# First tile behind two norms as (x · root + z) / root, value weights kept outside the ring, the last sum on TensorE and VectorE

## The chip, the cores and the metric

The program runs on the 8 cores of one Trainium2 chip. Each core runs the same instructions on its own slice of tokens, and no data passes between cores during the run. The metric is the device time in microseconds (us) of the slowest core, as the median of several executions.

Engine names in the profile: PE is TensorE's matmuls, PEld its weight loads, DVE is VectorE, ACT ScalarE, POOL GpSimd, SP the queue that issues most DMAs.

## The reference: what is computed

One layer of a streaming encoder, for 1024 prompt tokens and 32 decode tokens (float32):

```
h = RMSNorm(x); q|k|v|u = h @ w_in                  # 1024 -> 4 x 512
attn = 8-head attention over own chunk + 8 previous chunks (decode: 512 cached keys + 32 new)
pool = per-group map of (trailing mean over 2/4/8/16 frames - frame)
x1 = x  + RMSNorm([attn|pool] @ w_out)
x2 = x1 + RMSNorm(square(relu(RMSNorm(x1) @ w_ff1)) @ w_ff2)      # 1024 -> 4096 -> 1024
x3 = x2 + RMSNorm(sigmoid(x2 @ w_gate) * (p @ w_ple))
```

It returns x3 and the new keys, values and pooling rows.

## The kernel before, in words

Each core owns 128 prompt tokens and 4 decode tokens, 132 columns (`OWN`). It also needs the 512 prompt tokens before its own and all 32 decode tokens, for keys and values. Activations lie transposed: 128 partitions hold one eighth of the 1024 channels, and 8 such tiles (`KT`) lie side by side. `xb`, `xa`, `yg`, `xf`, `yf` are such [8 tiles x 132] tensors. Each engine has one instruction stream in program order, written out by hand, and semaphores are the only order between engines. So the order of the code of one engine is the order of its work.

**Values.** The first stage multiplies the 5 tiles of 128 key tokens by the value weights, in 8 steps k over the channels. Both factors are split into a high and a low part, and a step has three blocks of 5 matmuls: L469 (high x high), L475 (low x times high weight) and L478 (high x times low weight). At k = 0 the first two token tiles go ahead of the rest, in L460, L463 and L466. Between L469 and L475 stands `sample_values(k)` (L434), 4 narrow float32 matmuls (32 columns of weights each) for the values of the decode tokens; for the last step it stands behind L478. ScalarE makes the high parts (L774 of the weights, L777 of x), VectorE the low ones (L936, L946). The raw weights come in with DMAs into a ring of slots `w_raw`, high parts go into the neighbouring slot `w_part`, low parts into `wv_part`. Ahead of the last step stands L447, the sum of squares for the first norm.

**Keys, queries, attention.** Three matmuls per tile (L415 to L417) make the keys, again from split factors. Loads of later weights (`load`, L334) wait on `w_used`, which TensorE raises when it is done with a slot. `sample_scores` (L579) multiplies the decode queries first by the cached keys `kc`, then by the new keys `kt`, and waits ahead of both for `k_t`, the count of key halves that VectorE has put out.

**The norms.** Four times the kernel needs x + z / root, with z the product times its gain and root the square root of the mean square. TensorE sums the squares (L695) and ScalarE takes the root (L780, semaphore `norm_root`). `inverse` (L1092) is VectorE's reciprocal, in place in `rs`. `normed_sum` then multiplies a piece of tiles by `rs` (L939) and adds x (L942), for the pieces 0 | 1 | 2-3 | 4-5 | 6-7. TensorE takes up the next product (L630) when the first piece is there. Norm 0 stands ahead of FF1 (result `xg`), norm 2 ahead of the gate product (`xa`), norm 3 at the end (`xb`, the output). TensorE's embedding product (L690) stands between the sum of squares and the product that waits. In the last norm VectorE takes tiles 0 to 4 in three pieces and GpSimd tiles 5 to 7, and four DMAs store them.

## Time and profile before

| What | Value |
|---|---|
| Median of 3 runs | 270.19 us (270.13 to 273.21) |
| The profiled execution, its own time | 269.85 us |
| Its span on the slowest core (core 2) | 268.0 us (other cores 266.8 to 267.9) |
| TensorE matmul busy | 257.4 us, 96% |
| VectorE / ScalarE / GpSimd busy | 82.5 / 65.7 / 27.7 us |
| DMA | 61.87 MB, mean 231 GB/s |
| Mean granted TensorE clock, core 2 | 0.990 |

The span goes from the first to the last instruction of a core; 1.85 us of the execution's time lie outside it. Times in the rows count from the span's start. Matmuls are pipelined, so the distance between two starts is what one costs, not its length. A float32 matmul shows as two records.

### The profile page before, as it was taken

The numbers are of one execution on the slowest core, as the hardware profiler recorded it, in microseconds if no ns is written. First come the engines' busy times: TensorE is split into PE (matmuls) and PEld (weight loads), VectorE is DVE, ScalarE is ACT, GpSimd is POOL, SyncE is SP. The second block draws the span as 40 slices with busy tenths as digits, with TensorE's granted clock in tenths as the row PEclk, the third lists the DMA queues.
The fourth block names the chain that finished last, engine by engine and source line by source line (L and its number), as shares of the span: only waits on it lengthen the run. The fifth ranks groups of instructions, "written<-read, shape, count | busy, mean of one in ns | idle before, by whom it ended". The sixth has DMA issues, their size and how long they took to land.

```text
span 268.0 us, 4829 instructions; the slowest of 8 cores (266.8 to 268.0 us)
## 1 busy us (share of the span) xinstructions
PE 257.4 (96%) x2089; PEld 240.9 (90%) x2089; DVE 82.5 (31%) x181; ACT 65.7 (25%) x126; POOL 27.7 (10%) x42
## 2 busy tenths in 40 slices
PE   7999999999999999999999999999999999999980
PEld 7677779999989888998999999999999999998970
DVE  1599426015444425019114111110000000206156
ACT  5596116013314334322112111110000000003150
POOL 3153000000910000110700000000000000000003
PEclk9999999999999999999999999999999999999995
DMA  6999599985745739999999999999999994000002
GB/s 147 255 313 282 158 237 283 304 299 163 184 98 179 209 68 274 298 320 342 324 345 336 296 310 332 343 323 338 334 309 312 345 322 163 4 0 2 0 0 81
DMA packets 21956, 61.87 MB, mean 231 GB/s; under 512 B 4112, under 2 KB 6672, under 8 KB 21680
## 3 DMA queue, kind: packets, MB, share of 16 engines
q1 hardware_dynamic: 21648, 61.34, 73.2%
q8 instruction: 16, 0.26, 0.4%
q10 hardware_dynamic: 288, 0.23, 0.3%
q14 instruction: 4, 0.03, 0.0%
HBM read 60.30 MB, written 1.26 MB: 230 GB/s over the span
## 4 chain that ended last, share of the span: by engine, by line
PE 92%; DVE 3%; DMA 1%; ACT 1%; issue 0%; DVEq 0%; ACTq 0%
PE ps L630 33%; PE ps L757 21%; PE ps L508 6%; PE ps L415 4%; PE ps L475 4%; PE ps L417 4%; PE ps L416 4%; PE ps L469 4%; PE ps L478 3%; PE ps L537 2%; PE ps L567 2%; PE ps L552 1%; DMA vec<-vecs 1%; DVE rs L1092 1%; PE ps L434 1%; PE ps L695 1%
## 5 line engine op out<-in xcount | busy, mean ns | idle before, releaser
L630 PE MATMUL ps<-xg,w_raw 128*128 128x132 f32 x512 | 58.0, 276 | 0.4 <-DVE xg L942 0.4
L630 PEld LDWEIGHTS ps<-xg,w_raw 128*128 128x128 f32 x512 | 57.7, 190 | 0.6 <-DVE xg L942 0.6
L757 PE MATMUL ps<-hid,w_raw 128*128 128x132 f32 x512 | 57.8, 276 | 0.0
L757 PEld LDWEIGHTS ps<-hid,w_raw 128*128 128x128 f32 x512 | 57.7, 190 | 0.0
L415 PE MATMUL ps<-xs,w_part 128*128 128x336 f32 x64 | 21.2, 331 | 0.0
L417 PE MATMUL ps<-xs,w_part 128*128 128x336 f32 x64 | 20.3, 317 | 0.0
L416 PE MATMUL ps<-xs,w_part 128*128 128x336 f32 x64 | 20.2, 316 | 0.0
L1153 POOL TENSOR_TENSOR yg<-yg,rs 128x528 f32<-128x528 f32 (+1 forms) x3 | 3.8, 1271 | 141.9 <-DVE rs L1092 128.6
L889 ACT ACTIVATE sq<-ps 128x396 f32<-128x396 f32 (+1 forms) x8 | 3.1, 391 | 61.3 <-PE ps L757 55.4
L1126 DVE SCALAR_TENSOR_TENSOR hr<-ps,rf 128x264 f32<-128x264 f32 x16 | 6.7, 432 | 35.5 <-PE ps L630 35.3
L508 PE MATMUL ps<-xg_own,w_raw 128*128 128x132 f32 (+1 forms) x128 | 16.3, 289 | 0.0
L508 PEld LDWEIGHTS ps<-xg_own,w_raw 128*128 128x128 f32 x128 | 16.2, 190 | 0.0
L630 PE MATMUL ps<-mix,w_raw 128*128 128x132 f32 x128 | 15.8, 279 | 0.0
L910 ACT ACTIVATE hid<-hr 128x264 f32<-128x264 f32 x16 | 6.6, 423 | 37.1 <-DVE hr L1126 37.1
L774 ACT ACTIVATE w_part<-w_raw 128x512 fp32r<-128x512 f32 (+1 forms) x12 | 9.2, 767 | 25.0 <-DMA w_raw<-w_stream 23.0
L630 PEld LDWEIGHTS ps<-mix,w_raw 128*128 128x128 f32 x128 | 14.8, 190 | 0.5 <-issue 0.4
L630 PE MATMUL ps<-xa,w_raw 128*128 128x132 f32 x128 | 14.8, 278 | 0.5 <-DVE xa L942 0.5
L630 PEld LDWEIGHTS ps<-xa,w_raw 128*128 128x128 f32 x128 | 14.6, 190 | 0.7 <-DVE xa L942 0.7
L939 DVE TENSOR_TENSOR yg<-ps,vec 128x396 f32<-128x396 f32 (+1 forms) x8 | 3.3, 427 | 33.8 <-ACT sq L889 33.8
L415 PEld LDWEIGHTS ps<-xs,w_part 128*128 128x128 f32 x64 | 12.1, 188 | 0.6 <-issue 0.2
L416 PEld LDWEIGHTS ps<-xs,w_part 128*128 128x128 f32 x64 | 12.1, 188 | 0.0
L417 PEld LDWEIGHTS ps<-xs,w_part 128*128 128x128 f32 x64 | 12.0, 188 | 0.0
(124 smaller groups left out, 279.0 us busy)
## 6 DMA issues: line engine op xcount, KB each, us to landing
w_raw<-w_stream SPq DMA_DIRECT2D x97, 512.0 KB, 15.6
bias<-bias_p SPq DMA_DIRECT2D x8, 320.0 KB, 4.5
x_raw<-x_t SPq DMA_DIRECT2D x7, 346.0 KB, 10.2
kc<-cache_k SPq DMA_DIRECT2D x1, 1024.0 KB, 8.8
vc<-cache_v SPq DMA_DIRECT2D x1, 1024.0 KB, 13.3
xa<-x_t SPq DMA_DIRECT2D x1, 528.0 KB, 16.1
w_raw<-w_stream SPq DMA_DIRECT2D x2, 256.0 KB, 5.4
inv<-inv_n SPq DMA_DIRECT2D x1, 296.0 KB, 13.7
```

Of the source, the lines that this page charges most:

```text
L415: pe.matmul(out, hi, a_hi, start=first, stop=False)
L416: pe.matmul(out, hi, a_lo, start=False, stop=False)
L417: return pe.matmul(out, lo, a_hi, start=False, stop=last)
L469: pe.matmul(ps[:, t, :], xs[:, k, 0, token_tile(t)], w_hi, start=first, stop=False)
L475: pe.matmul(ps[:, t, :], xs[:, k, 1, token_tile(t)], w_hi, start=False, stop=False)
L478: mm = pe.matmul(ps[:, t, :], xs[:, k, 0, token_tile(t)], w_lo, start=False, stop=last)
L508: mm = pe.matmul(out, w[:, k, :], xg_own[:, k, col], start=(k == 0), stop=(k == KT - 1))
L630: mm = pe.matmul(out, w[:, k, :], right(k), start=(first and k == ks[0]), stop=(last and k == ks[-1]), skip_group_check=shared)
L757: mm = pe.matmul(out_at(1, m), w[:, k, :], hid[:, f, :], start=(f == 0), stop=(f == FT - 1))
L774: return act.activation(out, in_, ACT.Copy)
L910: act.activation(two(hid, p), hr[p % 2][:, :, :], ACT.Square).then_inc(hid_put, 1)
L1126: dve.scalar_tensor_tensor(out=hr[p % 2][:, :, :], in0=in_bank(HID_BANK[p % 6], 2), scalar=0.0, in1=over_tiles(rf[:, :], 2), op0=ALU.max, ...
```

## The change

Four places change.

- **Opening.** The four raw value weight tiles get a place of their own, `v_raw`, outside the ring. The low parts go where the raw weights were. All 32 matmuls of `sample_values` stand behind the last step. The high part of the first half tile is copied by VectorE (new semaphore `wv_first_high`) instead of ScalarE.
- **Decode scores.** The wait for `k_t` moves from ahead of the cached keys to ahead of the new keys.
- **First tile behind norms 0 and 2.** ScalarE writes the root into `r_root`. GpSimd makes x · root + z of tile 0 into `x_first_tile`. VectorE multiplies this by `rs` behind its reciprocal, where it multiplied and added before. The pieces after it stay.
- **The last norm.** GpSimd has no part. VectorE scales tiles 4-5, 6-7 and 0-3 and adds x for tiles 0-3. TensorE adds x and the scaled product of tiles 4 to 7 with the identity as weights, and ScalarE copies the sums out of PSUM. Three DMAs store instead of four.

```diff
-Y_PIECES, Y_POOL = ((0, 2), (2, 4), (4, 5)), (5, 8)
+Y_TENSOR, Y_VECTOR = ((4, 6), (6, 8)), ((0, 4),)
...
-    wv_part = at("wv_part", [KT, D_ATTN], ("late", o + 4 * KT * U_COLS), F32R)
+    v_raw = [at(f"v_raw{i}", [KT * P], ("late", o + 4 * KT * U_COLS + i * SLOT)) for i in range(W_K0 - W_V)]
...
+    r_root = at("r_root", [OWN], ("norm", 0))
+    x_first_tile = at("x_first_tile", [OWN], ("norm", 4 * OWN + 16))
...
-                sp.dma_start(w_raw[slot_of(r)][:, :], w_stream[r]).then_inc(raw_in[slot_of(r)], 16)
+                to = v_raw[r - W_V] if r < W_K0 else w_raw[slot_of(r)]
+                sp.dma_start(to[:, :], w_stream[r]).then_inc(raw_in[slot_of(r)], 16)
...
-            for n, (lo, hi) in enumerate(Y_PIECES):
+
+            def store_y(lo, hi):
+                sp.dma_start(y_t[:, lo:hi, :], xb[:, lo:hi, :]).then_inc(y_out, 16)
+
+            sp.wait_ge(y_copied, 1)
+            store_y(*Y_TENSOR[0])
+            for n, piece in enumerate(Y_VECTOR):
                 sp.wait_ge(y_put, n + 1)
-                sp.dma_start(y_t[:, lo:hi, :], xb[:, lo:hi, :]).then_inc(y_out, 16)
-
-            sp.wait_ge(y_out, 16 * (len(Y_PIECES) + 1))
+                store_y(*piece)
+
+            sp.wait_ge(y_out, 16 * (len(Y_TENSOR) + len(Y_VECTOR)))
...
-            def sample_values(k):
-
-                pe.wait_ge(sample_gained, k + 1)
-                for j in range(PAIRS):
-                    dims = slice(D_ATTN * (k % 2) + P * j, D_ATTN * (k % 2) + P * (j + 1))
-                    mm = pe.matmul(ps[quarter_rows(j), KEY_TILES, 0:P], xg_s[:, k, :], w_raw[slot_of(W_V + k // 2)][:, dims], start=(k == 0), stop=(k == KT - 1))
+            def sample_values(ks):
+
+                pe.wait_ge(sample_gained, ks[-1] + 1)
+                for k in ks:
+                    w = v_raw[k // 2]
+                    for j in range(PAIRS):
+                        c = D_ATTN * (k % 2) + P * j
+                        mm = pe.matmul(ps[quarter_rows(j), KEY_TILES, 0:P], xg_s[:, k, :], w[:, c:c + P], start=(k == 0), stop=(k == KT - 1))
                 return mm
...
-                w_hi, w_lo = w_part[s + 1][:, half], wv_part[:, k, :]
-
-                pe.wait_ge(wv_high, k + 1)
+                w_hi, w_lo = w_part[s + 1][:, half], w_part[s][:, half]
+
+                pe.wait_ge(wv_high if k else wv_first_high, max(k, 1))
...
-                if not last:
-                    sample_values(k)
...
-                    mm = sample_values(k)
+                    mm = sample_values(range(KT))
...
-                pe.wait_ge(k_t, 2 * PAIRS)
                 pe.wait_ge(s_max, N_HEADS - 2)
                 for lo, hi in ((0, CACHE), (CACHE, SKEYS)):
+                    if lo:
+                        pe.wait_ge(k_t, 2 * PAIRS)
...
+            pe.wait_ge(ple_put, 4)
+            for n, (lo, hi) in enumerate(Y_TENSOR):
+                pe.matmul(ps[:, Y_BANK[n], 0:(hi - lo) * OWN], ident[:, :], xa[:, lo:hi, :], start=True, stop=False)
+            for n, (lo, hi) in enumerate(Y_TENSOR):
+                pe.wait_ge(y_scaled, n + 1)
+                pe.matmul(ps[:, Y_BANK[n], 0:(hi - lo) * OWN], ident[:, :], yg[:, lo:hi, :], start=False, stop=True).then_inc(y_mm, 1)
...
-                    act.wait_ge(first_half_in if k == 0 else raw_in[slot_of(r)], 16)
-                    copy(w_part[slot_of(r) + 1][:, half], w_raw[slot_of(r)][:, half]).then_inc(wv_high, 1)
-
-                if k != 1:
+                    act.wait_ge(raw_in[slot_of(r)], 16)
+                    copy(w_part[slot_of(r) + 1][:, half], v_raw[k // 2][:, half]).then_inc(wv_high, 1)
+
+                if k > 1:
                     split_values()
...
-            norm(0, rs)
+            norm(0, r_root)
...
-            norm(2, rs)
+            norm(2, r_root)
...
-            act.wait_ge(y_put_pool, 1)
-            act.dma_start(y_t[:, slice(*Y_POOL), :], xb[:, slice(*Y_POOL), :]).then_inc(y_out, 16)
+            for n, (lo, hi) in enumerate(Y_TENSOR):
+                act.wait_ge(y_mm, n + 1)
+                copy(xb[:, lo:hi, :], in_bank(Y_BANK[n], hi - lo)).then_inc(y_copied, 1)
+            act.wait_ge(y_copied, 2)
+            act.dma_start(y_t[:, lo:hi, :], xb[:, lo:hi, :]).then_inc(y_out, 16)
...
-                    dve.wait_ge(wv_high, k + 1)
-                    sub(wv_part[:, k, :], w_raw[s][:, half], w_part[s + 1][:, half]).then_inc(wv_low, 1)
+                    dve.wait_ge(wv_high if k else wv_first_high, max(k, 1))
+                    sub(w_part[s][:, half], v_raw[k // 2][:, half], w_part[s + 1][:, half]).then_inc(wv_low, 1)
...
+                    s = slot_of(W_V)
+                    dve.wait_ge(first_half_in, 16)
+                    dve.tensor_copy(w_part[s + 1][:, 0:D_ATTN], v_raw[0][:, 0:D_ATTN]).then_inc(wv_first_high, 1)
...
+            def inverse(n, out, root):
                 dve.wait_ge(norm_root, n + 1)
-                dve.reciprocal(out[:, :], out[:, :]).then_inc(norm_inv, 1)
+                dve.reciprocal(out[:, :], root[:, :]).then_inc(norm_inv, 1)
                 dve.wait_ge(norm_inv, n + 1)
...
-            def normed_sum(out, x, y, pieces, done):
+            def normed_sum(n_norm, out, x, y, pieces, done):
 
                 nonlocal so_far
+                dve.wait_ge(first_sum, n_norm // 2 + 1)
+                mul(out[:, 0, :], x_first_tile[:, :], rs[:, :]).then_inc(done, 1)
+                pieces = pieces[1:]
                 for n, (lo, hi) in enumerate(pieces):
                     mul(y[:, lo:hi, :], y[:, lo:hi, :], over_tiles(rs[:, :], hi - lo)).then_inc(scaled, 1)
...
-            inverse(3, rs)
-            normed_sum(xb, xa, yg, Y_PIECES, y_put)
+            inverse(3, rs, rs)
+            for lo, hi in Y_TENSOR + ((0, Y_TENSOR[0][0]),):
+                mul(yg[:, lo:hi, :], yg[:, lo:hi, :], over_tiles(rs[:, :], hi - lo)).then_inc(y_scaled, 1)
+            dve.wait_ge(y_scaled, 3)
+            for lo, hi in Y_VECTOR:
+                add(xb[:, lo:hi, :], xa[:, lo:hi, :], yg[:, lo:hi, :]).then_inc(y_put, 1)
...
+            def first_tile(n, x, y):
+                pool.wait_ge(norm_root, n + 1)
+                mul(x_first_tile[:, :], x[:, 0, :], r_root[:, :]).then_inc(rooted, 1)
+                pool.wait_ge(rooted, n // 2 + 1)
+                add(x_first_tile[:, :], x_first_tile[:, :], y[:, 0, :]).then_inc(first_sum, 1)
+
+            pool.wait_ge(x_gained, 1)
+            pool.wait_ge(post_y, 1)
+            first_tile(0, xf, yf)
...
-            last = slice(*Y_POOL)
-            pool.wait_ge(post_y, 12)
-            pool.wait_ge(norm_inv, 4)
-            mul(yg[:, last, :], yg[:, last, :], over_tiles(rs[:, :], Y_POOL[1] - Y_POOL[0])).then_inc(y_scaled_pool, 1)
-            pool.wait_ge(y_scaled_pool, 1)
-            add(xb[:, last, :], xa[:, last, :], yg[:, last, :]).then_inc(y_put_pool, 1)
+            pool.wait_ge(x1_put, 2)
+            pool.wait_ge(post_y, 5)
+            first_tile(2, xb, yg)
```

TensorE in the opening: one whole value step (the second, k = 1) before. `sample_gained`, `x_low`, `wv_low`, `x_high` and `wv_high` count the operands that VectorE and ScalarE have made.

```order
L478 MATMUL ps<-wv_part,xs 128x512 x2
L469 MATMUL ps<-w_part_74,xs 128x512 [waits x_high,wv_high]
L469 MATMUL ps<-w_part_74,xs 128x512 x4
L434 MATMUL ps<-w_raw_49,xg_s 32x128 [waits sample_gained]
L434 MATMUL ps<-w_raw_49,xg_s 32x128 x3
L475 MATMUL ps<-w_part_74,xs 128x512 [waits x_low]
L475 MATMUL ps<-w_part_74,xs 128x512 x4
L478 MATMUL ps<-wv_part,xs 128x512 [waits wv_low]
L478 MATMUL ps<-wv_part,xs 128x512 x4
```

And the same step after; L483, L487 and L490 are the lines that were L469, L475 and L478:

```order
L483 MATMUL ps<-w_part_74,xs 128x512 [waits x_high,wv_high]
L483 MATMUL ps<-w_part_74,xs 128x512 x4
L487 MATMUL ps<-w_part_74,xs 128x512 [waits x_low]
L487 MATMUL ps<-w_part_74,xs 128x512 x4
L490 MATMUL ps<-w_part_73,xs 128x512 [waits wv_low]
L490 MATMUL ps<-w_part_73,xs 128x512 x4
```

The decode matmuls have left every step. They stand behind the last block of the last step, ahead of the first key matmul:

```order
L490 MATMUL ps<-w_part_79,xs 128x512 [waits wv_low]
L490 MATMUL ps<-w_part_79,xs 128x512 x4
L448 MATMUL ps<-v_raw_95,xg_s 32x128 [waits sample_gained]
L448 MATMUL ps<-v_raw_95,xg_s 32x128 x7
L448 MATMUL ps<-v_raw_96,xg_s 32x128 x8
L448 MATMUL ps<-v_raw_97,xg_s 32x128 x8
L448 MATMUL ps<-v_raw_98,xg_s 32x128 x8
L427 MATMUL ps<-xs,w_part_74 128x336 [waits in_root,wk_low]
```

So they moved from inside the steps to one run of 32 in front of the keys (`v_raw_95` to `v_raw_98` are the four raw value weight tiles).

VectorE behind norm 0, before, from the reciprocal on:

```order
L1092 RECIPROCAL rs<-rs 128x132 [waits norm_root,x_gained,post_y]
L939 TENSOR_TENSOR yf<-yf,rs 128x132 [waits norm_inv]
L942 TENSOR_TENSOR xg<-xf,yf 128x132 [waits scaled]
L939 TENSOR_TENSOR yf<-yf,rs 128x132
L939 TENSOR_TENSOR yf<-yf,rs 128x264
L942 TENSOR_TENSOR xg<-xf,yf 128x132 [waits scaled]
L939 TENSOR_TENSOR yf<-yf,rs 128x264
```

And after, where the wait for GpSimd's `first_sum` is new:

```order
L1118 RECIPROCAL rs<-r_root 128x132 [waits norm_root,x_gained,post_y]
L962 TENSOR_TENSOR xg<-x_first_tile,rs 128x132 [waits first_sum,norm_inv]
L962 TENSOR_TENSOR yf<-yf,rs 128x132
L965 TENSOR_TENSOR xg<-xf,yf 128x132 [waits scaled]
L962 TENSOR_TENSOR yf<-yf,rs 128x264 x2
L965 TENSOR_TENSOR xg<-xf,yf 128x264 [waits scaled]
```

GpSimd at the same place, before:

```order
L1198 TENSOR_TENSOR diff<-diff,u_ext 128x4x128
L1153 TENSOR_TENSOR xf<-xa,vec 128x1056 [waits pv_mm,xa_in,gains_made]
L1153 TENSOR_TENSOR yg<-yg,rs 128x528 [waits norm_inv,post_y]
L1150 TENSOR_TENSOR xb<-xa,yg 128x528 [waits x1_scaled]
L1153 TENSOR_TENSOR yg<-yg,rs 128x528
L1150 TENSOR_TENSOR xb<-xa,yg 128x528 [waits x1_scaled]
```

And after:

```order
L1231 TENSOR_TENSOR diff<-diff,u_ext 128x4x128
L1186 TENSOR_TENSOR xf<-xa,vec 128x1056 [waits pv_mm,xa_in,gains_made]
L1186 TENSOR_TENSOR x_first_tile<-xf,r_root 128x132 [waits norm_root,post_y,x_gained]
L1183 TENSOR_TENSOR x_first_tile<-x_first_tile,yf 128x132 [waits rooted]
L1186 TENSOR_TENSOR yg<-yg,rs 128x528 [waits norm_inv,post_y]
L1183 TENSOR_TENSOR xb<-xa,yg 128x528 [waits x1_scaled]
```

One multiplication takes the place of one multiplication and one addition on VectorE, and two small GpSimd operations are new. At norm 2 the same happens with `xb` and `yg`, at the end of GpSimd's stream.

VectorE in the last norm, before:

```order
L1092 RECIPROCAL rs<-rs 128x132 [waits norm_root,post_y]
L939 TENSOR_TENSOR yg<-yg,rs 128x264 [waits norm_inv]
L942 TENSOR_TENSOR xb<-xa,yg 128x264 [waits scaled]
L939 TENSOR_TENSOR yg<-yg,rs 128x264
L939 TENSOR_TENSOR yg<-yg,rs 128x132
L942 TENSOR_TENSOR xb<-xa,yg 128x264 [waits scaled]
L942 TENSOR_TENSOR xb<-xa,yg 128x132 [waits scaled]
```

And after:

```order
L1118 RECIPROCAL rs<-rs 128x132 [waits norm_root,post_y]
L962 TENSOR_TENSOR yg<-yg,rs 128x264 [waits norm_inv]
L962 TENSOR_TENSOR yg<-yg,rs 128x264
L962 TENSOR_TENSOR yg<-yg,rs 128x528
L965 TENSOR_TENSOR xb<-xa,yg 128x528 [waits y_scaled]
```

TensorE's last matmuls after (before, the third L708 row of these was its last):

```order
L643 MATMUL ps<-xa,w_raw_58 128x132 x7
L708 MATMUL ps<-sq,ones 128x132 [waits post_sq,norm_root]
L708 MATMUL ps<-sq_sums,ones 128x132 [waits post_sum]
L708 MATMUL ps<-sq,ones 128x132 [waits last_sq]
L786 MATMUL ps<-xa,ident 128x264 [waits ple_put]
L786 MATMUL ps<-xa,ident 128x264
L789 MATMUL ps<-yg,ident 128x264 [waits y_scaled] x2
```

The sum of tiles 4 to 7 moved from VectorE and GpSimd to TensorE, and its way out to ScalarE.

## Rows read from the trace of the kernel before

**Rows 1.** The page: busy time by engine; the chain that ended last, by line.
```profile
PE 257.4 (96%) x2089; PEld 240.9 (90%) x2089; DVE 82.5 (31%) x181; ACT 65.7 (25%) x126; POOL 27.7 (10%) x42
...
PE ps L630 33%; PE ps L757 21%; PE ps L508 6%; PE ps L415 4%; PE ps L475 4%; PE ps L417 4%; PE ps L416 4%; PE ps L469 4%; PE ps L478 3%; PE ps L537 2%; PE ps L567 2%; PE ps L552 1%; DMA vec<-vecs 1%; DVE rs L1092 1%; PE ps L434 1%; PE ps L695 1%
```
**Rows 2.** Timeline of TensorE's matmuls, one value step: start, length (us), engine, line, count.
```profile
23.89 1.32 PE L469 MATMUL ps<-w_part,xs 128*128 128x512 f32 x5
25.14 0.42 PE L434 MATMUL ps<-w_raw,xg_s 128*32 128x128 f32 x8
25.50 1.43 PE L475 MATMUL ps<-w_part,xs 128*128 128x512 f32 x5
26.77 1.32 PE L478 MATMUL ps<-wv_part,xs 128*128 128x512 f32 x5
27.93 0.39 PE L469 MATMUL ps<-w_part,xs 128*128 128x512 f32 x1
```
**Rows 3.** The same view where the decode values are weighed (32 narrow records).
```profile
105.01 1.08 PE L604 MATMUL ps<-vc,pts 128*32 128x128 f32 x32
```
**Rows 4.** Timeline of the opening; in brackets the idle time before and its releaser.
```profile
5.16 0.51 ACT L777 ACTIVATE xs<-x_raw,vec 128x276 fp32r<-128x276 f32 x1
...
5.82 1.19 PE L460 MATMUL ps<-w_part,xs 128*128 128x512 f32 x2 [0.61 <-ACT xs L777]
...
8.51 1.48 PE L469 MATMUL ps<-w_part,xs 128*128 128x512 f32 x3
...
12.79 0.87 ACT L777 ACTIVATE xs<-x_raw,vec 128x692 fp32r<-128x692 f32 x1 [0.39 <-DMA x_raw<-x_t]
...
15.82 1.34 PE L469 MATMUL ps<-w_part,xs 128*128 128x512 f32 x5
```
**Rows 5.** Timeline at the second pair's key weights.
```profile
60.45 1.23 DVE L936 TENSOR_TENSOR w_part<-w_raw,w_part 128x1024 fp32r<-128x1024 f32 x1 [3.69 <-ACT w_part L774]
...
64.55 0.19 PEld L415 LDWEIGHTS ps<-xs,w_part 128*128 128x128 f32 x1
```
**Rows 6.** Timeline at the decode scores.
```profile
97.51 1.06 PE L579 MATMUL ps<-kc,q_s 128*32 128x512 f32 x8 [0.26 <-DVE kt L939]
```
**Rows 7.** Timeline at two norms: ahead of FF1, and ahead of the gate.
```profile
122.96 0.37 ACT L780 ACTIVATE rs<-ps,eps 128x132 f32<-128x132 f32 x1 [0.58 <-PE ps L695]
...
123.46 0.98 DVE L1092 RECIPROCAL rs<-rs 128x132 f32<-128x132 f32 x1 [0.24 <-ACT rs L780]
...
124.81 0.30 DVE L942 TENSOR_TENSOR xg<-xf,yf 128x132 f32<-128x132 f32 x1
...
125.16 10.05 PE L630 MATMUL ps<-xg,w_raw 128*128 128x132 f32 x87 [0.43 <-DVE xg L942]
...
244.20 14.76 PE L630 MATMUL ps<-xa,w_raw 128*128 128x132 f32 x128 [0.46 <-DVE xa L942]
```
**Rows 8.** Timeline: GpSimd's last running sum and a VectorE reciprocal at the same time.
```profile
69.68 0.51 POOL L1150 TENSOR_TENSOR run<-run 128x149 f32<-128x149 f32 x1
69.98 0.17 DVE L1037 RECIPROCAL inv_sum<-row_sum 128x1 f32<-128x1 f32 x1 [0.24 <-ACT prob L838]
```
**Rows 9.** Timeline of the end; a store's landing; a stretch with the granted clock (PEclk).
```profile
123.86 0.39 ACT L774 ACTIVATE ple<-ps 128x264 f32<-128x264 f32 x1 [0.53 <-PE ps L690]
...
245.16 0.43 DVE L942 TENSOR_TENSOR xa<-xb,yg 128x264 f32<-128x264 f32 x1
...
262.27 1.20 POOL L1153 TENSOR_TENSOR yg<-yg,rs 128x396 f32<-128x396 f32 x1 [128.59 <-DVE rs L1092]
...
262.63 1.13 DVE L942 TENSOR_TENSOR xb<-xa,yg 128x264 f32<-128x264 f32 x1
...
263.79 2.58 SPq L406 DMA_DIRECT2D y_t<-xb  x3
...
y_t<-xb SPq DMA_DIRECT2D x2, 132.0 KB, 1.8
...
262.50:263.00 0.50, 0.00 (x0) 0.00 (x0) 0.47 (x2) 0.00 (x0) 0.50 (x1) 0.58 0.00 0
```

22 lines of the change are left out of this document (12 added, 10 removed).

## The prediction

> **What bounds the kernel now.** I read the page first: TensorE is busy 257.4 of 268.0 us, and the chain that ended last runs almost wholly through its matmul lines [rows 1]. So an edit is worth what it takes from TensorE's own stream, from one of its few waits, or from the tail in which it has nothing to do. Then I read the timeline at the four places of the change. In the opening the distances between the starts of TensorE's blocks say what the decode matmuls cost inside a step [rows 2], and a similar run of narrow matmuls says what they cost in one piece [rows 3]. The feeding engines' rows say whether TensorE would catch up with them [rows 4, 5]. At the decode scores and the two norms the brackets show TensorE's wait [rows 6, 7]. At the end I look at what VectorE and GpSimd do to each other [rows 9]. The profiled execution took 269.85 us, of which 268.04 are the span. The median of the runs is 270.19, 0.34 more. I sum against the former and add 0.34.
>
> **Opening, decode matmuls: the largest term.** From the start of L478 to the next step's L469 it is 27.93 - 26.77 = 1.16 us for 5 matmuls. From L469 to L434 it is 1.25, from L434 to L475 0.36 and from L475 to L478 1.27 [rows 2]. So the decode block costs 0.36 itself, and 0.09 + 0.11 for the change of form on either side, together 0.56. Seven of the eight blocks leave the steps: 7 x 0.56 = 3.9 us off. They come back behind the last step, where one block stood already and the change of form is paid already. In rows 3, 32 records (four such blocks) go from 105.01 to about 106.02, so one is 0.25. Seven more cost 1.8. Net 3.9 - 1.8 = **2.1 us off**. If each costs 0.36 in the run too, 2.5 come back and 1.4 is left; at 0.22 (the pure pitch without the run's ends, an estimate from the same rows) it is 2.4.
>
> This holds only if TensorE is not waiting for the split operands. It is tight at the start: step k = 2 begins at 15.82, and its x high part is there at 12.79 + 0.87 = 13.66 [rows 4]. With two decode blocks fewer and the gain below TensorE comes to it at about 14.6, one us behind it. Later steps need less than they are given: a step will take 3 x 1.16 = 3.5 us, and nothing on TensorE's side of rows 2 is a wait. The sum of squares and the loads that wait for `w_used` come earlier with TensorE. The last weights' release is later in its step, by the longer run, but still earlier in time. Further on, the second pair's key weights are split at 61.68, and their first use is at 64.55 [rows 5]. Even if the loads did not move, 2.9 us of margin cover the shift.
>
> **Opening, first half tile.** ScalarE's x high part starts at 5.16, behind its own copy of the weights, and TensorE starts at 5.82, having waited for it [rows 4]. With the copy on VectorE x starts when it has landed; I take 0.25 us earlier, bounds 0 and 0.5. TensorE's pace there is slow: L469's first three matmuls take 1.48 us together where five take 1.34 at 15.82, so they start some 0.43 apart and not 0.23 [rows 2, 4]. If the pace doubles at the same moment as before, 0.25 us of early start buy half a matmul, **0.1 us**.
>
> **Decode scores.** L579 waits 0.26 us for VectorE's key half [rows 6]; the cached half no longer needs it, and the new half comes up most of that row's 1.06 us later, when it is there. **0.25 us off**, bounds 0 and 0.3.
>
> **First tile behind two norms.** TensorE idles 0.43 and 0.46 us ahead of FF1 and of the gate product [rows 7]. These are the caps of the gain. The root is there at 123.33, VectorE's reciprocal runs from 123.46 to 124.44, the sum of tile 0 follows from 124.81 to 125.11, and TensorE starts at 125.16. GpSimd's two operations of 132 elements: the nearest row is 0.51 for 149 [rows 8], so 0.47 each. They start at about 123.47 and end with one hand-over of 0.08 at 124.49. VectorE then needs 0.1 to hear of it, multiplies (0.30) and is done at 124.9, 0.2 earlier than now. So GpSimd, not the reciprocal, ends last, by less than 0.1. The later pieces shift by the addition that is gone and are there in time ahead of FF1; at the gate, where TensorE goes through a piece of one tile in 0.7 us, I leave 0.05 for them. **0.2 + 0.15 us off**, bounds 0.8 off and (rival B) 1.6 on. GpSimd has no work queued behind these, and ScalarE none more.
>
> **The end.** Now VectorE and GpSimd start together. VectorE's sum of 264 elements at 262.63 takes 1.13 us where the same shape took 0.43 at 245.16 [rows 9]: it stands until GpSimd's multiplication ends at 263.47. The last store is issued until 263.79 + 2.58 = 266.37 and the span ends 1.7 later. After the change VectorE is alone. From 262.17, a tenth ahead of GpSimd's 262.27, it multiplies 264, 264 and 528 elements and adds 528. The elements are as many as six operations of 264; at 0.43 less some 0.07 of overlap each, an estimate, that is 2.15 us, up to 264.3. Its store, issued at once, lands 1.8 us later by the 132 KB row and perhaps 0.3 more for 264 KB; with 0.4 us of closing the span ends at 266.8. Beside it TensorE needs 0.45 us for a matmul of 264 columns (twice 132) from 262.7, and ScalarE copies 264 elements in 0.39: these two paths end at 263.8 and 264.3, so they are level with VectorE. Three stores in half a us share the engines, for which I leave 0.25. 268.04 - 267.05 = **1.0 us off**. At worst TensorE runs at half pace: in 262.5 to 263 the granted clock is 0.58, thus it falls from 2.4 to 1.2 GHz there [rows 9], 3.5 us behind the gate product's end at 258.96 [rows 7] with only a few sums between. Then the second copy is ready at 265.2, and 0.5 is left of the gain. The early matmuls with `xa` keep TensorE at work some 0.9 us longer, so I expect the fall behind the first of the two.
>
> What the Trainium skill says on that, beside the sum: "TensorE: Matmul & The Clock Gate", section "What's actually happening", says that the array is at half rate by default and that only activity releases it. It speaks against work given to an idle TensorE. By it both last matmuls could be slow and the end would be worth 0.5; by the trace's row the first still finds the full clock.
>
> **The sum.** 2.1 + 0.1 + 0.25 + 0.35 + 1.0 = 3.8 us. 269.85 - 3.8 = 266.05, and with 0.34 **266.4 us**, 1.4% below the median. A difference of about 2%, 5.4 us, is what a measurement of this kernel can tell from none.
>
> **Rivals.**
>
> A. The decode matmuls were filler, and a wait for x takes their place. For: x arrives by DMA, ScalarE waited 0.39 us for it at k = 2, and TensorE is only 2.2 us behind x there (15.82 against 13.66 [rows 4]). The change takes 1.2 of these by then, so any engine or DMA that comes 1 us later than before is seen. Against: x came at its own pace, and nothing in the change delays it. If 1.5 us are lost so, the time is 267.9; if all 3.9 are, 270.3. 8%, nearly all of it on the former.
>
> B. GpSimd and the reciprocal shut each other out, as the sums at the end did. For: GpSimd and VectorE start within 0.02 us of each other at both norms. Then either GpSimd waits until 124.44 and TensorE starts 0.8 later than now, or the reciprocal waits as long. Against: in rows 8 a reciprocal of one element starts at 69.98 and runs its 0.17 while GpSimd's sum, 69.68 to 70.19, is not done; but one element is little evidence for 132. Price: 2 x 0.8 + 0.35 = 1.95, so 268.3. 10%.
>
> By the skill's page "SBUF — State Buffer", section "SBUF: two separate sides", GpSimd shares its port pair as an exclusive lock with VectorE operations that read two SBUF tensors or run in a two-port mode. The end of this trace agrees, 1.13 against 0.43 us. A reciprocal reads one tensor; if it ran in the two-port mode, the page's rule would give 268.3.
>
> C. Slower: the pace of TensorE doubles later. At the slow pace a step costs 15 x (0.43 - 0.23) = 3.0 us more. Now it doubles between the L469 block at 8.51 and the one at 15.82 [rows 4], a stretch from which two decode blocks go. If it came three steps later, the change would end at 266.4 + 9 = 275.4; it decides from a delay of 3.8 / 0.47 = 8 us (at the slow pace 0.47 of each us is lost). Against: TensorE works through from its first block with fewer gaps than before. 3%.
>
> D. More than I count: the run at 0.22 a block, the full 0.43 and 0.46 at the norms, the end at 1.3, 0.5 in the start: 2.4 + 0.5 + 0.3 + 0.85 + 1.3 = 5.35, so 264.8. At or past it 8%.
>
> **How the numbers follow.** The forecast holds 71%, and its own terms spread it from 265.3 to 267.4. A 8%, B 10%, C 3%, D 8%. The range 264.9 to 268.3 takes in the forecast, B, most of A and the inner part of D. Only D passes 264.8, so faster by over 2%: 9%. Only C passes 275.6, hardly: 2%. Within 2%: 89%.
>
> **What the changed profile would show.** Value steps 3.5 us apart instead of 4.04; 32 decode matmuls in one run of about 2.0 us; the first key matmul 2.2 us earlier; no wait ahead of the cached keys; `first_sum` ending VectorE's wait by 0.1 us and TensorE's idle time near 0.25 at both norms; no VectorE sum over 0.8 us at the end and the last store issued some 2.2 us behind the reciprocal's end. I would be wrong if a wait for `x_high` or `x_low` appears in the steps, if the reciprocal takes over 1 us or GpSimd's pair over 1.2, or if the last copy out of PSUM comes after VectorE's sum.

## The result, and the profile after

The changed kernel took 266.95 us (median) against 270.16 us of the kernel before on the same chip: ratio 0.9876, 95% interval 0.984 to 0.9913. In some executions, whatever the kernel, two or more cores of a die show a lower granted clock (0.81 to 0.90) and take some 8% longer or more; those, one of the six here, are left out of the ratios and of every count below, and the other five took 266.76 to 267.67 us. The forecast was 266.4. The profiled execution took 266.94 us, its span 264.9, against 269.85 and 268.04.

The page of the changed kernel, busy time by engine and the chain that ended last, by line (to be read beside [rows 1]):

```profile
PE 256.4 (97%) x2097; PEld 242.0 (91%) x2097; DVE 81.5 (31%) x178; ACT 65.9 (25%) x127; POOL 27.1 (10%) x44
...
PE ps L643 33%; PE ps L770 22%; PE ps L520 6%; DMA x_raw<-x_t 4%; PE ps L427 4%; PE ps L429 4%; PE ps L428 4%; PE ps L483 3%; PE ps L487 3%; PE ps L490 3%; PE ps L549 2%; PE ps L579 2%; PE ps L564 2%; PE ps L708 1%; PE ps L448 1%; DVE yg L962 1%
```

TensorE is as full as before, with one new entry: a transfer of x holds 4% of the chain. It stands in the opening. The opening on core 1, the slowest, in the timeline: TensorE, then ScalarE (L483 is the first of three matmul lines of a value step, L794 ScalarE's copy of the raw weights):

```profile
8.72 0.86 PE L490 MATMUL ps<-w_part,xs 128*128 128x512 f32 x3
...
10.50 0.63 ACT L794 ACTIVATE w_part<-v_raw 128x512 fp32r<-128x512 f32 x1 [0.82 <-DMA v_raw<-w_stream]
...
11.18 1.44 PE L483 MATMUL ps<-w_part,xs 128*128 128x512 f32 x5 [1.60 <-ACT w_part L794]
...
14.22 0.87 ACT L797 ACTIVATE xs<-x_raw,vec 128x692 fp32r<-128x692 f32 x1 [0.23 <-DMA x_raw<-x_t]
...
15.23 0.47 PE L483 MATMUL ps<-w_part,xs 128*128 128x512 f32 x1 [0.32 <-ACT xs L797]
...
23.43 1.33 PE L487 MATMUL ps<-w_part,xs 128*128 128x512 f32 x5
24.59 1.32 PE L490 MATMUL ps<-w_part,xs 128*128 128x512 f32 x5
...
26.91 1.33 PE L487 MATMUL ps<-w_part,xs 128*128 128x512 f32 x5
...
37.44 1.95 PE L448 MATMUL ps<-v_raw,xg_s 128*32 128x128 f32 x64
39.32 0.42 PE L427 MATMUL ps<-xs,w_part 128*128 128x336 f32 x1
```

The steps are 26.91 - 23.43 = 3.48 us apart, not 4.04 [rows 2], and the 64 decode records stand in one run. But TensorE is done with step 0 at 9.6 and idles until 11.18. It waits for ScalarE's copy, which begins at 10.50, when the second half of the first weight tile has landed. Step 2 waits once more, for x. So on this core the transfers set the start. On every other core TensorE waits there too, though not always for this landing: on cores 0, 2, 3 and 6 ScalarE went from its copy of x straight to this copy, the half tile was there already, and step 1 began 0.74 to 0.92 us behind its landing, not 0.70 or 0.71. The wait was there before the change. The kernel before, core 5, TensorE and ScalarE at the same place:

```profile
10.86 0.63 ACT L774 ACTIVATE w_part<-w_raw 128x512 fp32r<-128x512 f32 x1 [0.42 <-DMA w_raw<-w_stream]
...
11.54 1.42 PE L469 MATMUL ps<-w_part,xs 128*128 128x512 f32 x5 [1.10 <-ACT w_part L774]
```

In the profile of before the distance from the last matmul start of step 0 to the first of step 1 was 0.79, 1.80, 0.23, 0.98, 1.13, 1.49, 0.23 and 1.30 us on cores 0 to 7; 0.23 is the plain pace. Only cores 2 and 6 did not wait, and the page, and so every row read ahead of the prediction, is of core 2.

The decode scores (for [rows 6]) and the two norms (for [rows 7]), core 1, timeline:

```profile
95.42 1.06 PE L592 MATMUL ps<-kc,q_s 128*32 128x512 f32 x8
96.30 0.24 PE L592 MATMUL ps<-kt,q_s 128*32 128x32 f32 x8
...
120.87 0.37 ACT L800 ACTIVATE r_root<-ps,eps 128x132 f32<-128x132 f32 x1 [0.58 <-PE ps L708]
...
121.37 0.98 DVE L1118 RECIPROCAL rs<-r_root 128x132 f32<-128x132 f32 x1 [0.24 <-ACT r_root L800]
...
121.41 0.46 POOL L1186 TENSOR_TENSOR x_first_tile<-xf,r_root 128x132 f32<-128x132 f32 x1 [8.50 <-ACT r_root L800]
121.95 0.46 POOL L1183 TENSOR_TENSOR x_first_tile<-x_first_tile,yf 128x132 f32<-128x132 f32 x1
...
122.52 0.30 DVE L962 TENSOR_TENSOR xg<-x_first_tile,rs 128x132 f32<-128x132 f32 x1 [0.17 <-POOL x_first_tile L1183]
...
122.87 0.94 PE L643 MATMUL ps<-xg,w_raw 128*128 128x132 f32 x6 [0.23 <-DVE xg L962]
...
241.74 2.96 PE L643 MATMUL ps<-xa,w_raw 128*128 128x132 f32 x22 [0.29 <-DVE xa L962]
```

No wait is left ahead of the cached keys; g2_lump below, which keeps the old place of the wait, has its 0.26 us on this core again. At the norm the reciprocal takes its 0.98 us while GpSimd's two operations take 0.46 each, from 121.41 to 122.41, beside it. TensorE's idle time falls from 0.43 to 0.23, at the gate from 0.46 to 0.29. The end (for [rows 9]) on core 1, the issues by size, and a stretch with the granted clock in its fourth column of numbers:

```profile
258.82 0.98 DVE L1118 RECIPROCAL rs<-rs 128x132 f32<-128x132 f32 x1 [1.01 <-ACT rs L800]
259.83 1.40 DVE L962 TENSOR_TENSOR yg<-yg,rs 128x264 f32<-128x264 f32 x3
...
260.32 1.16 PE L789 MATMUL ps<-yg,ident 128*128 128x264 f32 x4 [1.28 <-DVE yg L962]
261.07 0.84 ACT L794 ACTIVATE xb<-ps 128x264 f32<-128x264 f32 x2 [2.35 <-PE ps L789]
261.26 0.71 DVE L965 TENSOR_TENSOR xb<-xa,yg 128x528 f32<-128x528 f32 x1
```

```profile
y_t<-xb SPq DMA_DIRECT2D x1, 264.0 KB, 2.5
y_t<-xb SPq DMA_DIRECT2D x1, 132.0 KB, 1.8
```

```profile
261.00:262.00 1.00, 0.48 (x3) 1.00 0.00 0
262.00:264.90 2.90, 0.00 (x0) 0.60 0.52 187
```

VectorE's four operations run from 259.83 to 261.97, 2.14 us, and none stands behind GpSimd. The granted clock is 1.00, the 2.4 GHz level, until both last matmuls are done.

To set the luck of single cores aside the stretches are compared by the median over the eight cores of each profile (us). The end counts from the start of the last reciprocal:

| stretch | before | after | change | forecast |
|---|---|---|---|---|
| landing of the second half weight tile | 10.31 | 9.69 | -0.62 | 0 |
| from there to the first key matmul (shortest of the cores) | 30.09 | 28.28 | -1.81 | -2.2 |
| first key matmul to decode scores | 56.43 | 56.10 | -0.33 | -0.25 |
| scores to FF1 | 27.65 | 27.45 | -0.20 | -0.20 |
| FF1 to gate product | 119.04 | 118.88 | -0.16 | -0.15, the gate product with it |
| gate product to the last reciprocal | 16.96 | 17.08 | +0.12 | |
| last reciprocal to the end | 6.92 | 6.05 | -0.87 | -1.0 |

Without the first line they make 3.25 us, and the medians of the runs differ by 270.16 - 266.95 = 3.21. That they agree so closely is partly chance, as the interval of the ratio goes from 2.4 to 4.3 us. The landing moves by itself: it spread from 9.26 to 10.84 over the cores before and from 9.16 to 10.48 after, and its median was 9.4 to 9.7 in every later profile in which the loads ahead of it were the same. All of those kernels have the raw weights outside the ring, so by this alone the place of the weights could be what helps. The other executions of the kernel before speak against it. The span of the median core was 267.0 us on average in 44 of them and 267.5 in the profiled one, so the profiled execution was one of the longer draws. In the five executions of the changed kernel the same figure is 264.0, so 3.0 us less. And e1_steps, which has the weights outside the ring, gains on its median core no more than its other stretches explain (below).

### The profile page after: what moved, and what is told of

The parts are those of the page before. It is cut to its first block, busy times and chain, and to the rows that moved or that the text cites. A ratio compares the mean times of both kernels' runs of the same rounds, so it can differ in the third digit from the quotient of the medians.

```text
span 264.9 us, 4846 instructions; the slowest of 8 cores (263.2 to 264.9 us)
## 1 busy us (share of the span) xinstructions
PE 256.4 (97%) x2097; PEld 242.0 (91%) x2097; DVE 81.5 (31%) x178; ACT 65.9 (25%) x127; POOL 27.1 (10%) x44
## 4 chain that ended last, share of the span: by engine, by line
PE 90%; DMA 4%; DVE 1%; ACT 1%; SPq 1%; POOL 1%; issue 0%; POOLq 0%; DVEq 0%; ACTq 0%
PE ps L643 33%; PE ps L770 22%; PE ps L520 6%; DMA x_raw<-x_t 4%; PE ps L427 4%; PE ps L429 4%; PE ps L428 4%; PE ps L483 3%; PE ps L487 3%; PE ps L490 3%; PE ps L549 2%; PE ps L579 2%; PE ps L564 2%; PE ps L708 1%; PE ps L448 1%; DVE yg L962 1%
## 5 line engine op out<-in xcount | busy, mean ns | idle before, releaser
L483 PE MATMUL ps<-w_part,xs 128*128 128x512 f32 x38 | 10.6, 408 | 1.9 <-ACT w_part L794 1.6
```

What stands on the lines that cost most here:

```text
L483: pe.matmul(ps[:, t, :], xs[:, k, 0, token_tile(t)], w_hi, start=first, stop=False)
```

## The experiments

Theory: the second half weight tile's landing sets the start of step 1, so what the change takes from TensorE ahead of it buys nothing. Rival: TensorE's own work sets the pace from its first matmul. The kernels whose labels start with the same letter ran on one chip together with the kernel before, and their ratios are to that. The column "from the landing" is the time from the landing of the second half weight tile to the first key matmul, shortest and median of the cores. The last column has the span of the median core, averaged over all executions (their number in brackets), less that of the kernel before on the same chip. It varies by about 0.2 us from one execution to the next, much less than the slowest core.

| kernel | ratio to before, 95% interval | profiled execution | from the landing | last reciprocal to end | median core against before |
|---|---|---|---|---|---|
| before | 1 | 269.85 | 30.09, 30.10 | 6.92 | 0 |
| after | 0.9876 (0.984 to 0.9913) | 266.94 | 28.28, 28.48 | 6.05 | -3.0 (5), before on other chips |
| e1_steps | 0.9967 (0.9926 to 1.0008) | 268.19 | 30.06, 30.10 | 6.16 | -1.5 (7) |
| e2_first | 0.9888 (0.9828 to 0.9947) | 269.16 | 28.28, 28.45 | 6.04 | -3.2 (4) |
| e3_norms | 0.9869 (0.983 to 0.9908) | 266.30 | 28.25, 28.41 | 6.07 | -3.1 (5) |
| e4_end | 0.9902 (0.9862 to 0.9941) | 267.73 | 28.27, 28.36 | 7.21 | -2.4 (7) |
| f1_fill | 0.9849 (0.9788 to 0.991) | 266.87 | 28.06, 28.20 | 6.13 | -3.3 (4) |
| f2_late | 0.9964 (0.9938 to 0.9991) | 268.54 | 28.27, 28.29 | 6.04 | -1.5 (12) |
| f3_halves | 0.9869 (0.9826 to 0.9912) | 267.03 | 28.27, 28.42 | 6.12 | -3.3 (6) |
| f4_stores | 0.9862 (0.982 to 0.9904) | 266.55 | 28.28, 28.40 | 6.13 | -3.2 (6) |
| g2_lump | 0.9926 (0.9903 to 0.995) | 268.20 | 28.34, 28.44 | 6.91 | -2.1 (4) |
| g3_busy | 0.9948 (0.9918 to 0.9977) | 267.72 | 28.24, 28.28 | 6.12 | -2.2 (10) |
| g1_warm | 0.9918 (0.9861 to 0.9976) | 266.28 | 28.06, 28.24 | 6.05 | -3.6 (5) |
| g4_warm | 0.9868 (0.9844 to 0.9891) | 266.27 | 28.24, 28.41 | 6.13 | -3.4 (3) |

**e1_steps: the changed kernel, the decode blocks in every step again.**

```diff
+                if not last:
+                    sample_values([k])
                 pe.wait_ge(x_low, k + 1)
...
-                    mm = sample_values(range(KT))
+                    mm = sample_values([k])
```

> The changed kernel with the decode matmuls back inside every value step (raw weights stay outside the ring). Theory: from step 1 on TensorE is its own bound, and before step 1 it waits for the second half of the first weight tile, so block 0 is filler there. Six blocks come back at 0.56 us and the run of 32 shrinks from 1.95 to 0.36: 6 x 0.56 - 1.59 = 1.8 us longer than the changed kernel, steps 4.04 us apart, start of step 1 unchanged against the landing of that half tile. Rival (the prediction's count): block 0 costs 0.56 as well, 2.3 us longer. Second rival: placing the raw weights outside the ring is what helps; then nothing changes here.

From the landing it is 30.06 us again, the 30.09 of before. So taking the decode blocks out of the steps is the opening's whole gain, 1.8 us of the 3.2, and the place of the raw weights alone gives none of it. The median core agrees: it lies 1.5 us below before in this run and 3.1 or 3.2 in e2_first and e3_norms on the same chip. The stretches behind the first key matmul make some 1.4 of the 1.5, which leaves nothing for an earlier landing.

**e2_first: ScalarE copies the first half tile again, and VectorE does not.**

```diff
-                if k > 1:
+                if k != 1:
                     split_values()
...
-                    dve.tensor_copy(w_part[s + 1][:, 0:D_ATTN], v_raw[0][:, 0:D_ATTN]).then_inc(wv_first_high, 1)
```

> The changed kernel with ScalarE copying the high part of the first half tile again. Theory: TensorE's first value matmul moves from about 5.3 to about 5.7 us on the median core, and the wait ahead of step 1 takes it all up: the same time as the changed kernel within 0.2 us. Rival (the prediction's): 0.1 to 0.5 us longer.

The first value matmul starts 0.38 us later on the median core (5.76 against 5.38), but the first key matmul comes at 38.02, where it came at 38.06. The wait ahead of step 1 takes it up: the distance to step 1 is 0.28 and not 1.13. That uses up nearly all of the wait, and on four cores nothing of it is left (0.23, the plain pace). Core 6 is a case by itself. Its first x landed at 7.37 us (4.62 on core 0), so its matmuls began at 8.06, and it alone set the 269.16 us of the profiled execution; the three other executions took 265.96 to 266.57. It returns below.

**e3_norms: the old first tile behind both norms** (`norm`, `inverse` and `normed_sum` as before, GpSimd's `first_tile` calls gone).

```diff
-            norm(0, r_root)
+            norm(0, rs)
-            norm(2, r_root)
+            norm(2, rs)
```

> The changed kernel with the old multiplication and addition of tile 0 behind norms 0 and 2 and no GpSimd operation there. Theory: TensorE idles 0.43 and 0.46 us again instead of 0.23 and 0.29, and the gate product loses its 0.12 us of a stall inside: together 0.2 to 0.3 us longer. Rival: none of it shows in the time, since VectorE's later pieces end last; then 0.0.

The stretches are those of before: scores to FF1 27.65, FF1 to gate 119.04, gate to reciprocal 16.95. That is 0.20 + 0.16 - 0.13 = 0.23 us longer than after. The time of the slowest core cannot show so little, and the median core's 0.1 us to e2_first is within its scatter.

**e4_end: the old end, GpSimd and VectorE together.**

```diff
-Y_TENSOR, Y_VECTOR = ((4, 6), (6, 8)), ((0, 4),)
+Y_PIECES, Y_POOL = ((0, 2), (2, 4), (4, 5)), (5, 8)
```

> The changed kernel with the last norm as before: VectorE five tiles in three pieces, GpSimd three. Theory: from the last reciprocal's start to the end of the span 6.9 us instead of 6.0, so 0.85 us longer, with one VectorE sum of 264 elements at 1.1 us. Rival: the larger store gives most of it back, under 0.4 us.

The end takes 7.21 and not 6.05 us on the median core (6.88 to 7.84 over the cores; why it is 0.3 over the 6.92 of before is open). In its timeline on core 0 VectorE's sum of 264 elements stands beside GpSimd's multiplication as in [rows 9]:

```profile
258.88 1.20 POOL L1173 TENSOR_TENSOR yg<-yg,rs 128x396 f32<-128x396 f32 x1 [18.65 <-DVE rs L1106]
...
259.24 1.13 DVE L953 TENSOR_TENSOR xb<-xa,yg 128x264 f32<-128x264 f32 x1
```

**f2_late: x for step 2 loaded ahead of the second half weight tile.** Nothing that an engine computes is touched.

```diff
             load_x(1)
+            load_x(2)
             sp.dma_start(v_raw[0][:, D_ATTN:2 * D_ATTN], w_stream[W_V, :, D_ATTN:2 * D_ATTN]).then_inc(raw_in[0], 16)
```

> The changed kernel with the load of x for step 2 (346 KB) put ahead of the load of the second half weight tile. Nothing that the engines do is changed. Theory: the half tile lands some 1.1 us later (346 KB at the 0.32 MB per us between the landings of the changed kernel), step 1 starts 1.1 later, and the first key matmul and the end move by 1.0 to 1.1 on the median core: 268.0 us. Rival (the wait ahead of step 1 is given back in the later steps, or TensorE's work sets the pace): under 0.4 at the first key matmul.

The half tile landed 1.23 us later (median 10.92), step 1 began 1.19 later and the first key matmul 1.30 later. From the landing it is 28.27 to 28.30 on six of eight cores: the landing and nothing else sets them. The rival allowed 0.4. The time rose by more, 268.54 against 266.94 us in the profiled executions, and cores 3 and 6 took 29.9. Timeline of TensorE on core 3, and its stretches with the granted clock (after busy time and count):

```profile
8.43 0.86 PE L492 MATMUL ps<-w_part,xs 128*128 128x512 f32 x3
11.84 2.02 PE L485 MATMUL ps<-w_part,xs 128*128 128x512 f32 x5 [2.55 <-ACT w_part L796]
13.66 2.32 PE L489 MATMUL ps<-w_part,xs 128*128 128x512 f32 x5
```

```profile
12.00:14.00 2.00, 2.00 (x6) 0.61 0.94 304
14.00:16.00 2.00, 2.00 (x6) 0.54 0.92 291
16.00:18.00 2.00, 2.00 (x10) 1.00 0.97 358
```

Behind an idle time of 2.55 us, and half a us into step 1, the granted clock reads near 0.5, the 1.2 GHz level, for 3 to 4 us. Five matmuls take 2.02 and 2.32 where they took 1.4. Core 6 did the same behind 1.92 us, and the two set the span, 266.6 and 266.2 where the six others have at most 265.5. Core 7 idled longest of all, 3.00 us, and kept its clock. So from this profile the wait may make the fall possible, and does not alone decide it.

**g3_busy: f2_late with five products of ones in that wait**, meant to fill it.

```diff
+                if k == 1:
+                    for _ in range(5):
+                        pe.matmul(ps[:, 7, 0:P], ones[:, :], ones[:, :], start=True, stop=True)
```

> f2_late (x for step 2 loaded ahead of the second half weight tile) with five products of ones by ones, ten records of 0.23 us, on TensorE between value steps 0 and 1, into a bank that is free. In f2_late cores 3 and 6 waited 2.95 and 2.32 us there, their matmuls then took 0.43 us for 3 us and more, with a granted clock of 0.54 to 0.61, and these two set the time. Theory (the wait lost them the clock): with 2.3 us of it filled no core falls back, from the landing to the first key matmul it is 28.3 on all, and the time falls by 1.0 to 1.5, to 267.6 us. Rival (the clock fell for another reason, as the draw of all cores together): one or two cores with a clock near 0.57 again and 268.8 us.

On core 3 the timeline reads:

```profile
9.25 1.28 PE L472 MATMUL ps<-ones 128*128 128x128 f32 x10
11.95 1.42 PE L488 MATMUL ps<-w_part,xs 128*128 128x512 f32 x5 [1.42 <-ACT w_part L799]
```

The ten records took 1.28 us, not the 2.3 I had set, so they fill half of the wait. No core fell back behind it, and seven of eight are at 28.24 to 28.30 from the landing. The eighth, core 7, is at 29.54 for another reason (below). The profiled execution is 0.8 us faster than that of f2_late. The intervals of the two ratios overlap, and no core of eight against two is little. The other executions decide it. Over the 12 of f2_late, 42 of 96 cores show a mean granted clock of 0.992 or less, and these have a span of 266.6 us on average against 264.4 of the others. Over the 10 of g3_busy it is 2 of 80 cores. In the changed kernel and the eight others with its end and neither this order of loads nor these products it is 3 of 360. The two ran on different chips, but the kernels of the same letter without this wait have one such core on each chip, of 128 and of 64. So the long wait loses the clock on nearly half of the cores, and work in half of the wait prevents that almost always.

**f1_fill: one decode block back, at the end of step 0, to fill the wait.**

```diff
+                if k == 0:
+                    sample_values([0])
                 if last:
-                    mm = sample_values(range(KT))
+                    mm = sample_values(range(1, KT))
```

> The changed kernel with one decode block (k = 0) back at the end of value step 0, the other seven in the run behind the last step. Theory (step 1 waits for the landing of the second half of the first weight tile, so TensorE has 1.1 us to spare there in the median core): the block fills that wait, step 1 starts as before, and the run is one block shorter; the first key matmul comes 0.24 us earlier on the median core, the span 0.2 shorter. Rival (TensorE sets the pace of the opening, as the prediction had it): the block costs its 0.56 in the step and gives 0.24 back, so the first key matmul comes 0.3 later.

Timeline of TensorE on core 3:

```profile
9.72 0.43 PE L448 MATMUL ps<-v_raw,xg_s 128*32 128x128 f32 x8
10.44 0.73 PE L483 MATMUL ps<-w_part,xs 128*128 128x512 f32 x2 [0.29 <-ACT w_part L796]
...
36.12 1.74 PE L448 MATMUL ps<-v_raw,xg_s 128*32 128x128 f32 x56
```

The block stands in the wait, step 1 still starts 0.71 us behind the landing, and from the landing it is 28.06, 0.22 less than after. The rival wanted 0.3 more. So block 0 was filler in the kernel before, on the six cores that waited, and the change took it from a wait and put it where it costs 0.22.

**f3_halves: the second weight tile in two loads, x for step 2 between them.**

```diff
+            for n in range(2):
+                cols = slice(n * D_ATTN, (n + 1) * D_ATTN)
+                sp.dma_start(v_raw[1][:, cols], w_stream[W_V + 1, :, cols]).then_inc(raw_in[slot_of(W_V + 1)] if n else third_half_in, 16)
+                load_x(2 + n)
```

> The changed kernel with the second weight tile loaded in two halves, x for step 2 between them: 256 KB fewer ahead of that x. Theory: x lands some 0.8 us earlier, step 2 never waits for it; since on the median core step 2 starts only 0.1 behind the end of step 1, the median moves by 0.1, but a core on which x comes late (14.2 us, core 1 of the changed kernel's profile, whose step 2 waited) gains up to 0.5, so the slowest core's time falls by 0.1 to 0.5. Rival: the order of the loads is worth nothing, or the added transfer costs 0.1.

Steps 1 and 2 are at most 3.57 us apart on every core, where core 1 of the changed kernel had 4.05. That wait is gone, but the slowest cores are now 4 and 5, for another reason, and the time did not move: the median core is 3.3 us below before, as in f4_stores with 3.2. Timeline of TensorE on core 5 and its granted clock:

```profile
6.80 0.70 PE L479 MATMUL ps<-w_part,xs 128*128 128x512 f32 x2 [1.71 <-ACT xs L802]
...
8.55 1.49 PE L488 MATMUL ps<-w_part,xs 128*128 128x512 f32 x3
9.83 1.49 PE L492 MATMUL ps<-w_part,xs 128*128 128x512 f32 x3
```

```profile
8.00:10.00 2.00, 2.00 (x6) 0.56 0.98 270
10.00:12.00 2.00, 2.00 (x7) 0.58 0.97 348
```

**f4_stores: VectorE's last sum and store in two.**

```diff
-Y_TENSOR, Y_VECTOR = ((4, 6), (6, 8)), ((0, 4),)
+Y_TENSOR, Y_VECTOR = ((4, 6), (6, 8)), ((0, 2), (2, 4))
```

> The changed kernel with VectorE's last sum and its 264 KB store made in two of 264 elements and 132 KB. Theory (the last landing, 2.4 us behind its issue, hangs on the size of the last store): the first part is issued 0.3 us earlier and the second lands in 1.9, so from the last reciprocal to the end it takes 5.8 us and not 6.05. Rival (the 528 KB in all set the end, at some 380 GB/s): the same 6.05, or 6.15 for the added store and operation.

It takes 6.13 us from the reciprocal to the end, so the rival was right: the size of the last store does not set it. Now the 132 KB stores take 2.0 to 2.2 us each.

**g2_lump: the kernel before with the opening alone,** without the move of the first half tile.

```diff
-    wv_part = at("wv_part", [KT, D_ATTN], ("late", o + 4 * KT * U_COLS), F32R)
+    v_raw = [at(f"v_raw{i}", [KT * P], ("late", o + 4 * KT * U_COLS + i * SLOT)) for i in range(W_K0 - W_V)]
...
-                if not last:
-                    sample_values(k)
...
-                    mm = sample_values(k)
+                    mm = sample_values(range(KT))
```

> The kernel before with the opening part of the change alone: raw value weights outside the ring, all eight decode blocks behind the last value step; ScalarE still copies the first half tile, and scores, norms and end are those of before. Theory: from the landing of the second half weight tile to the first key matmul it takes 28.3 us on most cores, as in the changed kernel, where it took 30.1 before, so the opening is worth 1.8 on the median core and the first half tile's move to VectorE nothing: 268.3 us. Rival (the move to VectorE matters together with the rest, or the prediction's 2.1): 2.1 or more from the landing, 268.0 or less; or 29.0 and more from the landing, if the earlier start was needed.

From the landing it is 28.34 us on the shortest core and 28.44 on the median, and the time is 268.20 us against the 268.3 expected, with all other stretches as before (one core lost 1.2 us more between keys and scores, which I can't explain). Over all executions the median core is 2.1 us below before, a little more than 1.8. With e1 this closes the account from both sides.

**g1_warm and g4_warm: 11 instead of 9 warm-up products,** with f1's block and without it.

```diff
-WARM_UP = 9
+WARM_UP = 11
```

> The changed kernel with decode block k = 0 at the end of value step 0 (as in f1_fill) and 11 instead of 9 warm-up products ahead of the first value matmul. Each is two records of 0.23 us, so they end at 6.0 to 6.1 us instead of 5.1 to 5.2, and the first value matmul starts up to 0.9 us later. Theory: on the median core nothing is lost, since step 1 starts 0.7 us behind the landing of the second half weight tile in any case, and one decode block is saved, 0.24; the cores whose first x came late and whose matmuls then stayed at 0.43 us until past 9 (core 4 of f1_fill, cores 4 and 5 of f3_halves, core 2 of the kernel before) had an idle 0.6 us or more ahead of the first value matmul, and with that idle time filled they keep 0.23. So the slowest core loses no more than its landing: 266.0 us. Rival (the pace has nothing to do with that gap): cores with a late pace as before, 266.2 to 266.5, or 0.3 to 0.9 slower for the later start.

> The changed kernel with 11 instead of 9 warm-up products and nothing else. Theory: as g1_warm, without the 0.24 us of the decode block: the interval from the landing of the second half weight tile to the first key matmul is 28.3 us on all but a core or two that wait for x, and none has 29 or more; 266.2 us. Rival: cores at 29.5 or above as in f1_fill and f3_halves, or all of them later by the 0.9 us of added matmuls.

Here the late pace is at issue. In the kernel before, core 2's matmuls of step 0 are 0.43 us apart until 9.4 us [rows 4]; on most cores they fall to 0.23 after the first few. The count that follows is over all 14 profiles, 112 cores. On 25 of them TensorE had idled 0.55 us or more between the last warm-up product and its first value matmul, and 8 of these kept 0.43 for six or more of the next 14 distances. Of the 87 others none did (three at most). The eight are among the slowest cores of their profiles: core 2 of before, core 4 of f1_fill, cores 4 and 5 of f3_halves, core 6 of e2_first, core 7 of g3_busy, and one each in e2_first and g2_lump. With 11 products no core of 16 idled over 0.17 us, and none stayed slow. Cores 2 and 6 of g1_warm were still at 29.1 and 28.9 from the landing, since TensorE began later there and the half tile landed early. The profiled executions took 266.28 and 266.27 us, as e3_norms did without the edit (266.30), and both ratios' intervals contain that of the changed kernel, 0.9876. Two of the other executions of g1_warm took 268.71 and 269.93 us, with one core each at 266.8 and 268.0; they have no trace, so 11 products do not rule out a late core, and what made these late is open. So the link between the gap and the pace is a count of cases in the profiles, without a gain in time that the runs could show. None of these kernels is shown to beat the changed one.

## Why the prediction was right, and where it was not

- **Size and side.** 266.4 forecast, 266.95 measured, within the range and within 2% of no change. Part of that is luck. The start from 269.85 took core 2 of the profile, the slowest by its late pace; cores 1 and 5, late by their landing, were within 0.2 us of it, and only so could the rows of one core stand for the time. And two errors in the largest term partly cancel. The sum of the gains was to be 3.8 us and is 3.25; the 0.55 between them are the misses below: 0.29 + 0.10 - 0.08 + 0.11 + 0.13.
- **Opening, decode matmuls: the step that failed is "This holds only if TensorE is not waiting for the split operands. It is tight at the start".** I looked for that wait at step 2 and found a microsecond of margin; it lay at step 1, for the weights. The rows read were of core 2, one of two cores without it. So six blocks' costs were saved and not seven: 6 x 0.56 = 3.36, less 0.22 for each of seven in the run, 1.54, makes the measured 1.81. The block in a run was mis-sized too, at 0.25; 0.22 (f1_fill) is what the prediction held as its other bound. The two errors partly cancel, 2.1 against 1.8.
- **First half tile, 0.1:** 0. The earlier start is real and ends in the same wait (e2_first).
- **Decode scores, 0.25:** 0.33. The stretch takes 56.43 us with the old wait (before, g2_lump) and 56.10 with the new one in every other kernel, e1_steps too.
- **First tile, 0.2 and 0.15:** 0.20 and 0.16 at the two places, but 0.12 came back inside the gate product and not 0.05. GpSimd ended at 122.41, the reciprocal at 122.35, as worked out.
- **End, 1.0:** 0.87. VectorE's 2.15 us is 2.14 in the trace. Mis-sized is the landing of the 264 KB, 2.5 us from its issue and not 2.1 to 2.35. The clock fell behind both last matmuls, not behind the first.
- **Rival A** (a wait takes the place of the matmuls) is the mechanism, with the weights in the place of x, at a price of 0.56 us (the block whose removal bought nothing), not 1.5. That the landing of the weights sets step 1 is shown by f2_late, that block 0 was filler by f1_fill. On four cores of the changed kernel ScalarE's queue holds the copy a little longer than the landing.
- **Rival B** fell at both norms: reciprocals of 0.98 us beside GpSimd's 0.46 and 0.46 at the first, 0.47 and 0.46 at the second. By the Trainium skill, "SBUF — State Buffer", section "SBUF: two separate sides", GpSimd and a VectorE operation with two SBUF inputs or in a two-port mode lock each other out. The trace agrees for the sum of two tensors (1.13 us again in e4_end), and shows that this reciprocal of one tensor is outside that lock.
- **Rival C** (the pace doubles later) did not come with the change: in its profile no core stayed at 0.43 us beyond 6.71 in step 0. But the mechanism is real. It is a draw of each core behind a gap ahead of its first matmul, as the count above has it, and costs some 1.3 us from the landing (29.5 to 29.7 against 28.3 on three cores), where three whole steps, 9 us, were the price.

Open is what decides whether a core with a gap keeps the slow pace (8 of 25 did), which cores lose their clock in f2_late's wait, and what makes a landing early or late.

## What to carry to other kernels

Read the wait ahead of each early step on every core, not on the slowest alone: the slowest core of one profile may be the one on which the usual wait is missing. Work that stands in such a wait is free and should stay there; moved out of it, it costs its full time. An order of loads that delays the operand of an early step costs its delay one for one, and more if TensorE idles so long that it loses its clock; a few filler products in such a wait kept it.

## What the runs showed of the hardware

- Opening loads of the same order landed up to 1.6 us apart on the eight cores of one execution (9.26 to 10.84), and step 1 followed 0.70 or 0.71 us behind it on five of the six cores that waited, 0.83 on the sixth.
- The granted clock of a row and the pace need not agree in the opening. Core 4 of f1_fill had 1.00 in each 2 us stretch from 4 to 12 us while its matmuls stood 0.43 apart until 9.9; core 5 of f3_halves, at the same pace, had 0.56 and 0.58.
- 32-column by 128 float32 matmuls cost 0.36 us for eight between others, with 0.20 for the change of form on both sides, and 0.22 in a run of 64.
- With TensorE idle for 1.5 to 3.0 us ahead of step 1 (f2_late), 42 of 96 cores had a mean granted clock of 0.992 or less and took 2.1 us longer than the others; with 1.28 us of products in that wait it was 2 of 80.
- Products of ones by ones took 0.23 us a record ahead of the first value matmul and 0.13 between steps 0 and 1 (g3_busy).
- 528 KB of output left in the same time as three or as four stores (6.05 and 6.13 us from the last reciprocal to the end).
